# Tile 0's expert slots: 68 in place of 84 in the fused stage, six rounds in place of four in each of the two stages behind it

### What does this kernel compute?

```python
def token_mixers(...):            # first half: one projection, attention and gating groups
    proj = h @ w_in
    ...
mix = token_mixers(h, w_in, ...)
x = x + gt1 * rms_norm(mix @ w_out, norm_g[1])
h = rms_norm(x, norm_g[2]) * (1 + sc2) + sh2
# peer(h, ...): 8 heads, 16 experts of 16384 for each head and token
qr = (xt @ w_q).reshape(n, PEER_HEADS, 2, PEER_DKEY // 2)
sc = jnp.einsum('nhpc,pkc->nhpk', qr, sub_keys)
...                               # top 16 of the sums of two top 16 lists: eidx; softmax: gate
ub = expert_u[eb]
a = jax.nn.gelu(jnp.einsum('td,thkd->thk', xb, ub))
vb = expert_v[eb]
out = jnp.einsum('thk,thkd->td', gb * a, vb)
x = x + gt2 * rms_norm(out, norm_g[3])
```

### What was edited?

The fused stage handles 68 slots of tile 0 in place of 84, one or two in each of its 44 steps. The output and routing stages behind it handle six rounds each in place of four. ScalarE's loop over chunk pairs is written out in both stages; in the output stage one slot is weighed ahead of each of the 24 accumulator copies (before, ahead of two of every three), in the routing stage one and two in turn ahead of the 16 copies (before, one ahead of each). The rounds done before the expert stage are 17 + 6 + 6 = 29.

```diff
--- before.py
+++ after.py
@@ -1022,7 +1022,8 @@
 
 
 
-FRONT_SLOTS = 84
+FRONT_SLOTS = 68
+OUT_ROUNDS, ROUTE_ROUNDS = 6, 6
 
 
 class Blocks:
@@ -1088,7 +1089,7 @@
                    21: (12, 13, 14, 15)}
     PAIR_AFTER = {10: (0, 1), 19: (2,), 20: (3,)}
     IN = 3
-    PER, BUSY = 2, FRONT_SLOTS // 2
+    slots_at = lambda s: range(FRONT_SLOTS * s // STEPS, FRONT_SLOTS * (s + 1) // STEPS) if s < STEPS else ()
     w_view = w_in[0].rearrange("(k p) n -> p k n", p=P)
     fold = proj_d[0:F * P, :].rearrange("(i r) c -> i r c", r=F)
     mix_fold = mix_d[0:F * P, :].rearrange("(i r) c -> i r c", r=F)
@@ -1345,8 +1346,9 @@
             for s in range(STEPS + 1):
                 if s:
                     take(s - 1)
-                if s < BUSY:
-                    slots.weigh(act, PER * s // R, PER * s % R)
+                own = slots_at(s)
+                if own:
+                    slots.weigh(act, own[0] // R, own[0] % R)
                 if s >= 3 and B.kind(s - 3) == "u":
                     store_gm(head_of(s - 3))
                 for pos in at_step[s][0:3]:
@@ -1355,10 +1357,10 @@
                     take_back(s - 1)
                 if s >= 2 and B.kind(s - 2) == "g":
                     root(head_of(s - 2))
-                if s < BUSY:
-                    slots.weigh(act, (PER * s + 1) // R, (PER * s + 1) % R)
-                    if s % 4 == 3 and s // 4 + 1 < PH:
-                        picker.exponentials(act, s // 4 + 1)
+                if len(own) > 1:
+                    slots.weigh(act, own[1] // R, own[1] % R)
+                if s % 4 == 3 and s // 4 + 1 < PH:
+                    picker.exponentials(act, s // 4 + 1)
                 for pos in at_step[s][3:]:
                     position(pos)
             for h in range(GM_HEADS - 2, GM_HEADS):
@@ -1447,24 +1449,27 @@
                 dve.sem_inc(S["psB_free"], 1)
 
             for s in range(STEPS + 1):
-                if s < BUSY:
-                    slots.dot(dve, PER * s // R, PER * s % R, slots.h2[:])
+                own = slots_at(s)
+                if own:
+                    slots.dot(dve, own[0] // R, own[0] % R, slots.h2[:])
                 for pos in at_step[s][0:1]:
                     position(pos)
-                if 0 < s <= BUSY:
-                    slots.add(dve, (PER * s - 1) // R, (PER * s - 1) % R)
+                if own and own[0]:
+                    slots.add(dve, (own[0] - 1) // R, (own[0] - 1) % R)
                 if s >= 2 and B.kind(s - 2) == "u":
                     gated(head_of(s - 2))
-                if s < BUSY:
-                    slots.dot(dve, (PER * s + 1) // R, (PER * s + 1) % R, slots.h2[:])
+                if len(own) > 1:
+                    slots.dot(dve, own[1] // R, own[1] % R, slots.h2[:])
                 for pos in at_step[s][1:3]:
                     position(pos)
-                if s < BUSY:
-                    slots.add(dve, PER * s // R, PER * s % R)
-                    if s // 4 + 1 < PH:
-                        picker.part(dve, s % 4, s // 4 + 1, 0, s // 4 + 1)
-                        if s % 4 == 3:
-                            picker.gate(dve, s // 4 + 1, 0, s // 4 + 1)
+                if len(own) > 1:
+                    slots.add(dve, own[0] // R, own[0] % R)
+                if s == STEPS:
+                    slots.add(dve, (FRONT_SLOTS - 1) // R, (FRONT_SLOTS - 1) % R)
+                if s // 4 + 1 < PH:
+                    picker.part(dve, s % 4, s // 4 + 1, 0, s // 4 + 1)
+                    if s % 4 == 3:
+                        picker.gate(dve, s // 4 + 1, 0, s // 4 + 1)
                 if s >= 2 and B.kind(s - 2) == "g":
                     normalise(head_of(s - 2))
                 if s and B.kind(s - 1) == "g":
@@ -1650,7 +1655,7 @@
         def _(pool):
             nc.gpsimd.memset(eps[:], EPS).then_inc(eps_set, 1)
             if slots:
-                for i in range(CHUNKS // 2):
+                for i in range(OUT_ROUNDS):
                     slots.gather_round(pool, base + 1 + i)
 
         @block.scalar
@@ -1667,12 +1672,16 @@
                         product.copy(act, 2 * i + j)
                         continue
                     for t, (at, n, _) in enumerate(tiles):
-                        if slots and t < R // 2:
-                            slots.weigh(act, base + i, R // 2 * j + t)
+                        k = NTL * (2 * i + j) + t
+                        slots.weigh(act, base + k // R, k % R)
                         act.wait_ge(acc_full[j], NTL * i + t + 1)
                         nc.scalar.copy(y[0:n, t, ds((2 * i + j) * CK, CK)], acc[t][0:n, 0:CK]).then_inc(copied[j], 1)
 
-            repeat(act, CHUNKS // 2, chunk_pair)
+            if product:
+                repeat(act, CHUNKS // 2, chunk_pair)
+            else:
+                for i in range(CHUNKS // 2):
+                    chunk_pair(i)
             act.wait_ge(eps_set, 1)
             if product:
                 product.wait_for(act, product.used, CHUNKS)
@@ -1707,7 +1716,7 @@
             if product:
                 repeat(dve, CHUNKS // 2, chunk_pair)
             if slots:
-                repeat(dve, CHUNKS // 2, lambda i: slots.sum_round(dve, base + i))
+                repeat(dve, OUT_ROUNDS, lambda i: slots.sum_round(dve, base + i))
             chain = Chain(dve, chain_v)
             dve.wait_ge(mod_in, 16 * sum(len(v) for v in vec.values()))
             for t, (at, n, _) in enumerate(tiles):
@@ -1894,7 +1903,7 @@
         @block.gpsimd
         def _(pool):
             if slots:
-                for i in range(CHUNKS // 2):
+                for i in range(ROUTE_ROUNDS):
                     slots.gather_round(pool, base + 1 + i)
 
         @block.scalar
@@ -1905,12 +1914,13 @@
             def chunk_pair(i):
                 for j in range(2):
                     for b in range(2):
-                        if slots:
-                            slots.weigh(act, base + i, R // 2 * j + b)
+                        for k in range(3 * (2 * i + j) + b, 3 * (2 * i + j) + 2 * b + 1) if slots else ():
+                            slots.weigh(act, base + k // R, k % R)
                         act.wait_ge(acc_full[b], 2 * i + j + 1)
-                        nc.scalar.copy(flat(qrT[:, ds(2 * (2 * i + j) + b, 1)]), acc[b][:, 0:W]).then_inc(copied[b], 1)
-
-            repeat(act, CHUNKS // 2, chunk_pair)
+                        nc.scalar.copy(qrT[:, 2 * (2 * i + j) + b], acc[b][:, 0:W]).then_inc(copied[b], 1)
+
+            for i in range(CHUNKS // 2):
+                chunk_pair(i)
             for t, (at, n, _) in enumerate(tiles):
                 act.wait_ge(scored, t + 1)
                 if t >= 2:
@@ -1920,7 +1930,7 @@
         @block.vector
         def _(dve):
             if slots:
-                repeat(dve, CHUNKS // 2, lambda i: slots.sum_round(dve, base + i))
+                repeat(dve, ROUTE_ROUNDS, lambda i: slots.sum_round(dve, base + i))
 
         @block.tensor
         def _(pe):
@@ -2289,9 +2299,9 @@
         done = FRONT_SLOTS // R
         with nc.sbuf_tensor("hT2", [P, KD, width(SECOND)], F32) as hT:
             output_stage(nc, "out2", SECOND, ident, x_prompt, x_sample, mods_d, w_out, mix_d, hT, x1_d, h2_d, slots, done)
-            done += D // CK // 2
+            done += OUT_ROUNDS
             routing_stage(nc, "route2", SECOND, ident, w_q, sub_keys, hT, scores_d, slots, done)
-            done += D // CK // 2
+            done += ROUTE_ROUNDS
         expert_stage(nc, ident, mods_d, x1_d, h2_d, scores_d, slots, done, experts, gates, outs)
```

### What did one profiled run look like?

The page is one execution under the profiler, slowest core; times in us unless marked ns, Lnnn a source line. Parts: engine busy times, 40 slices in busy tenths (PEclk is TensorE's granted clock), DMA queues, the critical chain, the costliest instruction groups (busy, mean ns, idle before and its releaser), DMA issues. The chain is left out here.

```text
span 4252.8 us, 35672 instructions
## 1 busy us (share of the span) xinstructions
PE 3163.2 (74%) x11696; PEld 1682.1 (40%) x11696; DVE 2168.9 (51%) x3377; ACT 888.9 (21%) x2196; POOL 1250.7 (29%) x1081
## 2 busy tenths in 40 slices
PE   5549666565788989885978777777777778777776
PEld 1129622563444556773543232223332323222321
DVE  0111253207777766334435555556666666565553
ACT  0000111112113435112012222222222222222222
POOL 0000000003444541121233343333444444344332
PEclk7779855787889999897999999999999999999998
DMA  9978733568999997785879999999999999999997
GB/s 358 409 264 273 240 105 97 176 226 325 358 384 365 392 356 249 259 301 195 306 287 422 422 422 421 422 422 422 421 422 422 422 422 422 422 422 422 422 422 317
DMA packets 408145, 1470.85 MB, mean 346 GB/s; under 512 B 43261, under 2 KB 231013, under 8 KB 267241
## 3 DMA queue, kind: packets, MB, share of 16 engines
q0 software_dynamic: 150352, 1092.11, 62.4%
q1 hardware_dynamic: 232866, 364.09, 24.6%
q10 hardware_dynamic: 24824, 13.37, 1.1%
HBM read 1434.43 MB, written 39.86 MB: 347 GB/s over the span
## 5 line engine op out<-in xcount | busy, mean ns | idle before, releaser
L2203 PE MATMUL exp_acc<-slots_v,exp_diag 128*128 128x512 f32 x1600 | 758.2, 620 | 259.2 <-ACT exp_diag L2143 246.2
L2203 PE MATMUL exp_acc<-exp_v_more,exp_diag 128*128 128x512 f32 x1568 | 748.1, 628 | 217.4 <-ACT exp_diag L2143 214.5
L498 DVE CUSTOM_DVE_ANT_0 slots_u<-slots_u,exp_h_odd 128x2048 f32<-128x2048 f32 x256 | 586.8, 2292 | 538.0 <-DMA slots_u<-in_expert_u_dram,experts 535.4
L498 DVE CUSTOM_DVE_ANT_0 slots_u<-slots_u,slots_h 128x2048 f32<-128x2048 f32 x256 | 585.0, 2289 | 247.3 <-DMA slots_u<-in_expert_u_dram,experts 215.4
L2053 POOL DMA_INDIRECT slots_u<-in_expert_u_dram,experts x392 | 381.3, 973 | 1056.2 <-DVE slots_dots L498 967.4
L1565 PE MATMUL front_low<-front_hT,front_w 128*128 128x384 f32 x1408 | 499.7, 506 | 113.8 <-DMA front_w<-in_w_in_dram 110.2
L2203 PEld LDWEIGHTS exp_acc<-slots_v,exp_diag 128*128 128x128 f32 x1600 | 297.8, 195 | 719.0 <-ACT exp_diag L2143 405.5
L2203 PEld LDWEIGHTS exp_acc<-exp_v_more,exp_diag 128*128 128x128 f32 x1568 | 299.0, 198 | 665.3 <-issue 457.1
L504 ACT ACTIVATE slots_gelu<-slots_dots 128x1 f32<-128x1 f32 x520 | 105.6, 203 | 1644.3 <-DVE slots_dots L498 1631.3
L485 POOL DMA_INDIRECT slots_u<-in_expert_u_dram,experts x120 | 236.9, 1974 | 670.0 <-DVE slots_sum L518 632.7
L518 DVE SCALAR_TENSOR_TENSOR slots_sum<-slots_v,slots_weight,slots_sum 128x2048 f32<-128x2048 f32 x116 | 272.0, 2345 | 242.9 <-ACT slots_weight L511 242.9
(11 more groups left out here) (336 smaller groups left out, 2542.9 us busy)
## 6 DMA issues: line engine op xcount, KB each, us to landing
ada_w<-in_w_ada_dram SPq DMA_DIRECT2D x48, 2048.0 KB, 23.8
proj_w<-in_w_in_dram SPq DMA_DIRECT2D x22, 2048.0 KB, 8.1
front_w<-in_w_in_dram SPq DMA_DIRECT2D x22, 2048.0 KB, 29.5
out_w<-in_w_out_dram SPq DMA_DIRECT2D x16, 2048.0 KB, 8.3
route_w<-in_w_q_dram SPq DMA_DIRECT2D x16, 2048.0 KB
slots_u<-in_expert_u_dram,experts POOLq DMA_INDIRECT x512, 17.3
exp_h_s<-h_d SPq DMA_DIRECT2D x8, 1024.0 KB, 9.7
mix_k_s<-in_cache_kv_dil_dram SPq DMA_DIRECT2D x24, 256.0 KB
```

The lines of the kernel that those rows point to most:

```text
L498: self.nc.vector.tensor_tensor_reduce(u, u, h2, 1.0, 0.0, ALU.mult, ALU.add, self.dots[:, e:e + 1])\
L2203: last = nc.tensor.matmul(acc[:, c * N:(c + 1) * N], lhsT, rows[:, c * N:(c + 1) * N], **flags)
```

### How long did it take before?

| what | value |
|---|---|
| median of 3 runs | 4250.6 us (4250.1 to 4261.91) |
| the profiled execution's own time | 4254.69 us |
| its span | 4252.8 us |
| mean granted TensorE clock | 0.895 |
| TensorE matmul busy | 3163.2 us (74%) |
| VectorE busy | 2168.9 us (51%) |
| ScalarE busy | 888.9 us (21%) |
| GpSimd busy | 1250.7 us (29%) |
| DMA moved | 1470.85 MB, mean 346 GB/s |
| projection matmuls of the fused stage (L1565), first to last start | 983.4 to 1678.5 us |
| matmuls of the second output stage (L1743) | 1733.8 to 1901.8 us |
| last matmul of the second routing stage (L1938) | 2144.4 us |

### Did it help?

Run time went down by 1.2%.

The change takes 4202.5 us (4197.0 to 4212.5, four runs) against 4251.0 us beside it: a ratio of 0.9883, with a 95% interval from 0.9858 to 0.9908. The profiled execution took 4212.5 us with a span of 4210.7 us, so that it is 42 us under the profiled execution before, where the medians are 48.5 us apart.

A forecast was written before the change was run, and what follows sets the result against it. The prediction took DMA to bound the fused stage's first half and TensorE the output and routing stages. It summed 4250.6 - 63 + 17 to near 4205 us, range 4175 to 4238.

The forecast's parts named there:

- DMA bytes bound its first half: Fused stage, first half: DMA share 0.99 and 1.02 at 382 to 390 GB/s, TensorE busy 118 of 160 us.
- 63 us off this stage: Fused stage: total saving taken, capped by the 110.2 us that TensorE waits for weights there.
- 55 us for the first half: Fused stage, first half: 2.5 us less in each of about 22 blocks.
- some 10 us behind it: Fused stage, second half: the last DMA waits give perhaps 10 us; otherwise nothing comes back.
- its best window: Fused stage, second half: TensorE busy 77.5 of 80 us, read as leaving nothing to gain.
- The length of a block: Fused stage, first half: 13.8 us from 32 matmul records; two slots and half a weight chunk take 13.6 us.
- one rate for all 16: Fused stage: moving 16 slots out was priced at 2.5 us less in each of about 22 blocks.
- put back 14 to 20 us: Output and routing stages: time returned over 16 chunks, each 21.5 us of DMA against 20.6 us of TensorE.
- a chunk's bytes over a rate of 390 GB/s: Output stage: three slots and a chunk of weights, 8.39 MB, take 21.5 us at that rate.
- The prediction's strongest rival: Output and routing stages: loads slow to 29.5 us, 9 us more per chunk, about 4330 us; slower given 0.06.
- to keep its length: Expert stage: unchanged length, since the same 29 rounds are done before it.

The follow-up runs named there:

- a second profile: The kernel after the change run and profiled once more with no edit: 4208.1 us, a ratio of 0.9891.

### Why the prediction came out right, and what in it was mis-sized

**What bounded the fused stage.** The prediction said that DMA bytes bound its first half, and this is the main cause of the gain. With all 84 slots still worked on and only the bytes of 16 left out, the fused stage ended 62.8 us earlier, against 65.1 us for the change, and the kernel took 4193.2 us. With all bytes kept and VectorE's two passes for 16 slots left out (74 us of its time), the stage ended 6 us earlier and the kernel took 4249.7 us, level with the 4253.6 us of before beside it. (GpSimd's issue of the gathers left out goes with their bytes, and the two were not told apart.) TensorE's waits for weights in the stage fell from 110.2 to 44.5 us in the change, about what the stage lost.

The weight loads are issued by SyncE and the gathers by GpSimd, and the trace shows them as two queues that both take time of the same 16 DMA engines: over the output stage's weight loads, before the change, gathers took 48.0% of it and SyncE's loads 33.3%. By the Trainium skill, page "DMA: Bandwidth & Descriptors", section "Issuing engines are not separate DMA queues", transfers run on the same 16 engines and interleave whichever engine started them. The trace agrees: a weight load pays for gathers that it has nothing to do with, as its landing in the fused stage took 29.5 us in the median before and 23.6 us after.

**The size of the gain.** The prediction took 63 us off this stage: 55 us for the first half, at 2.5 us for each of 22 blocks, and some 10 us behind it. The measured sum is 65.1 us, but it is made up otherwise, and that the two came so near is in part luck. The first 20 blocks took 41 us less (they were done at 1281 and 1242 us), which is 2.1 us for each, and the rest of the stage gave about 26 us more. TensorE's waits for weights behind these 20 blocks fell by 33 us, before and after:

```profile
PE front_low L1565 <- DMA front_w<-in_w_in_dram: 38.6, 5, 17.0
```

```profile
PE front_low L1570 <- DMA front_w<-in_w_in_dram: 5.9, 2, 3.8
```

So the second half, which the prediction took to be TensorE's from its best window (77.5 of 80 us busy), had more to give than was read there.

The length of a block was misread as well. The prediction divided all 370 matmul records of a stretch of 160 us by the 32 of a block and got 13.8 us. The records of the projection alone are 327 before and 389 after (the others are the mixer's):

```profile
core 0: us, PE busy (x) PEld busy (x), PEclk, DMA share, GB/s
1143.00:1303.00 160.00, 114.15 (x327) 64.08 (x326) 0.86 1.01 386
```

```profile
1143.00:1303.00 160.00, 135.35 (x389) 75.24 (x388) 0.95 0.96 353
```

A block took 160 x 32 / 327 = 15.7 us before and 13.2 us after, and DMA moved 386 GB/s x 15.7 us = 6.0 MB in one, where the prediction counted 5.24 MB of slots and weights and left out the stage's other loads and stores. The two slips hid each other: its bytes came to 13.6 us beside its block of 13.8 us. In the difference they dropped out, 2.5 us in this stretch as forecast. After the change DMA no longer filled the first half (353 GB/s where it had 386), and TensorE, of all matmuls, was busy 145.5 of the 160 us where it had 118. One long wait for weights near the stage's start stayed: 26.9 us, where it had been 22.9.

Nor is the gain even from slot to slot. With 76 slots in the fused stage it ended 42.7 us earlier, so the first eight slots moved out gave 42.7 us and the next eight 20 to 22 us. The prediction's price of one rate for all 16 did not show this.

**What was given back.** The prediction put back 14 to 20 us, from 0.9 us for each of 16 chunks in the output and routing stages alike (0.9 x 16 is 14; the 20 had no working). The profiles show 24.2 us, and the split was wrong: the output stage grew by 22.0 us (256.2 to 278.2; 20.9 in a second profile) and the routing stage by 2.2 us. This is the term that was mis-sized. Its total is less sure than its split. The profiled executions lie 42 us under before, and the medians of the change's two sessions 48.5 and 42.9 us; if the fused stage gained its 65 us in all of them, 17 to 22 us were given back over all. No trace shows one of the faster executions.

With the bytes of the eight added slots left out of the output stage, and all of their work kept, the stage took 259.1 us. So the bytes cost it, as the prediction said: 19 us in the matmul loop. The 3 us that are left come behind the loop, where TensorE waits 25.6 us for VectorE's first result and not 22.0; with four rounds in this stage and the same written-out loop it waits 21.8 us, so they go with the work of the eight slots. But a chunk's bytes over a rate of 390 GB/s do not give the price for both stages. The routing loop moved its gathers and weights beside 168.5 us of matmuls in one window of 169 us, at 364 GB/s, and TensorE hardly waited:

```profile
core 0: us, PE busy (x) PEld busy (x) DVE busy (x) ACT busy (x) POOL busy (x), PEclk, DMA share, GB/s
1935.00:2104.00 169.00, 168.54 (x512) 97.67 (x512) 100.54 (x67) 16.47 (x61) 78.71 (x48) 0.99 0.95 364
```

The output loop, with as many slots and as many bytes of weights, took 187 us at 347 GB/s. It had more to move, 65.3 MB in its window against 61.5 MB: two loads of 1 MB of the input fall into it, and more of the gathers' bytes. To fit into the 168 us that it took before, it would have needed 388 GB/s on end, and the routing loop needed 364. That may be why the one ran late and the other did not, but no run took the two loads out.

In the output loop TensorE ran out of weights, and when it did, ScalarE had no accumulator to copy, weighed no slot, and no buffer came free for the next gather. ScalarE's copies, otherwise 6.9 us apart, and GpSimd's gathers each have a hole (in brackets the idle time before, and what ended it):

```profile
1776.67 0.37 ACT L1678 COPY out_y<-out_acc 128x256 f32<-128x256 f32 x1 [16.46 <-PE out_acc L1752]
```

```profile
1780.72 2.24 POOL L485 DMA_INDIRECT slots_u<-in_expert_u_dram,experts x1 [13.87 <-DVE slots_sum L518]
```

The weight load then landed, but DMA stood half idle afterwards. Four stretches of 10 us around the longest wait show it:

```profile
core 0: us, PE busy (x) PEld busy (x) DVE busy (x) ACT busy (x) POOL busy (x), PEclk, DMA share, GB/s
1748.00:1758.00 10.00, 10.00 (x48) 8.81 (x47) 5.45 (x5) 0.77 (x3) 3.41 (x3) 1.00 1.04 412
1758.00:1768.00 10.00, 2.24 (x9) 1.65 (x8) 6.67 (x5) 0.77 (x3) 5.78 (x4) 0.68 1.02 392
1768.00:1778.00 10.00, 10.00 (x39) 8.42 (x39) 0.41 (x1) 0.77 (x3) 0.00 (x0) 0.81 0.89 333
1778.00:1788.00 10.00, 10.00 (x48) 8.81 (x47) 6.51 (x4) 0.77 (x3) 3.64 (x3) 1.00 0.42 150
```

DMA is at 1.02 and TensorE at 2.24 of 10 us while the weights are awaited; two stretches later TensorE is full again and DMA at 0.42 (150 GB/s), since no gather had been asked for (GpSimd was busy for 0.00 us in the stretch between). In the first half of that last stretch DMA stood still, at a share of 0.01:

```profile
1778.00:1783.00 5.00, 5.00 (x25) 4.41 (x24) 4.16 (x3) 0.00 (x0) 2.24 (x1) 1.00 0.01 3
```

With the 24 slots asked for as one, two and none in each chunk, in place of one every 7 us, the same bytes passed in 176 us. Why one rhythm keeps a weight load back and another does not is not shown packet by packet. Nor is it shown how much of the routing stage's ease is its rhythm, which is one and two in turn, and how much its fewer bytes.

The clock took a share. In the output loop before the change, TensorE's granted clock was 0.98 and its matmuls took 168.2 us; in the change it was 0.95 and they took 173.7 us, since the clock fell from its full 2.4 GHz when TensorE had stood waiting (means of 0.68 and 0.81 in two of the stretches above) and came back after it. So the 19 us of the loop are about 13.5 us more of waits (3.0 to 16.5 us) and 5.5 us of slower matmuls. In the first half of the fused stage the clock went the other way, from 0.86 to 0.95.

**The way it might have been slower.** The prediction's strongest rival was that weight loads in the later stages take 29.5 us to land, for 9 us in each of 16 chunks. In the output stage the median landing did rise, from 8.2 to 20.3 us, but a chunk of matmuls lasts 20.6 us. Four of the eight loads came in time, and the four waits for the others come to 16.5 us. The landing time alone does not tell the cost: with the bytes of eight slots left out it was still 17.1 us in the median, and TensorE waited 3.7 us.

**The expert stage** was said to keep its length, and did: 2083.5 and 2082.2 us.

### What carries over to other kernels?

Where background transfers share the DMA engines with a stage's own loads, price them by stage. In this kernel a background slot cost its bytes where TensorE waited for loads, and eight of them cost 2 us in the routing stage, where TensorE was full and its loads came in time. Add up all bytes of a stage, its small loads and stores too, and see what rate they need to fit beside the matmuls: 364 GB/s fitted here, and 388 GB/s did not. A late load can cost more than its wait, as the clock falls with it (5.5 us of slower matmuls beside 13.5 us of waits), and the engines that ask for the background transfers stand still, which leaves DMA a gap; what the gap costs was not measured. The rhythm in which the background transfers are asked for can matter too: it was worth 12 of 19 us in the output loop.

### What did the hardware show that was not expected?

Two matmul loops of the same length before, with as many gathers and weight bytes each, took 169 us and 187 us at DMA shares of 0.95 and 0.92, and the second had 3.8 MB more to move. A 2 MB weight load landed in 8.2 us in the median beside 16 gathered slots and in 20.3 us beside 24. It landed in 16.2 us beside 24 in another rhythm, and in 17.1 us where the bytes of eight of the 24 were left out, so that the number of gathered slots does not set it alone.
